# One-pass products of split values for the stick-breaking suffix sums of a two-layer decoder trunk

**Profiler page.** The page is one execution under the profiler, slowest core; times in us unless marked ns, Lnnn a source line. Parts: engine busy times, 40 slices in busy tenths (PEclk is TensorE's granted clock), DMA queues, the critical chain, the costliest instruction groups (busy, mean ns, idle before and its releaser), DMA issues.

```text
span 1659.9 us, 23894 instructions
## 1 busy us (share of the span) xinstructions
PE 1630.4 (98%) x7892; PEld 1340.8 (81%) x7892; DVE 1388.6 (84%) x1679; ACT 1122.3 (68%) x1393; POOL 109.4 (7%) x209
## 2 busy tenths in 40 slices
PE   8999999999999999999999999999999999999997
PEld 6877778888879778888888888888888888888885
DVE  6868777787677666889989989989989989989987
ACT  4666554443455564678778778778778778778785
POOL 0030010000002101720000000000000000000000
PEclk9999999999999999999999999999999999999999
DMA  9975547777559444699999999999999999999992
GB/s 380 360 277 196 211 164 295 302 269 266 199 223 386 153 153 153 238 380 357 360 373 365 359 374 363 362 369 362 376 368 371 361 369 364 355 371 368 368 376 112
DMA packets 74014, 514.85 MB, mean 310 GB/s; under 512 B 9108, under 2 KB 10333, under 8 KB 12254
## 3 DMA queue, kind: packets, MB, share of 16 engines
q1 hardware_dynamic: 72226, 508.64, 80.3%
q0 software_dynamic: 1152, 4.19, 0.7%
q10 hardware_dynamic: 572, 1.18, 0.2%
HBM read 511.88 MB, written 2.11 MB: 310 GB/s over the span
## 4 chain that ended last, share of the span: by engine, by line
PE 87%; DVE 5%; ACT 4%; issue 3%; POOL 1%; DMA 0%; DVEq 0%; ACTq 0%; POOLq 0%
PE ps L1464 26%; PE ps L1466 26%; PE ps L1465 26%; DVE wlo L333 2%; PE ps L1763 2%; ACT whi L325 1%; ACT vals L741 1%; DVE raw L342 1%; PE ps L1624 1%; DVE qk L1061 1%; PE ps L1937 0%; PE ps L1486 0%; PE ps L1510 0%; PE ps L1964 0%; PE ps L1644 0%
## 5 line engine op out<-in xcount | busy, mean ns | idle before, releaser
L333 DVE TENSOR_TENSOR wlo<-raw,whi 128x1024 fp32r<-128x1024 f32 x864 | 1011.4, 1221 | 148.0 <-ACT whi L325 147.6
L325 ACT ACTIVATE whi<-raw 128x1024 fp32r<-128x1024 f32 x864 | 863.8, 1053 | 205.5 <-PE ps L1466 197.6
L1464 PE MATMUL ps<-whi,hhi 128*128 128x512 f32 x1552 | 617.6, 398 | 3.1 <-DVE wlo L333 3.1
L1466 PE MATMUL ps<-wlo,hhi 128*128 128x512 f32 x1552 | 605.2, 390 | 0.0
L1465 PE MATMUL ps<-whi,hlo 128*128 128x512 f32 x1552 | 604.8, 390 | 0.0
L1464 PEld LDWEIGHTS ps<-whi,hhi 128*128 128x128 f32 x1552 | 291.4, 188 | 68.0 <-DVE wlo L333 4.8
L1466 PEld LDWEIGHTS ps<-wlo,hhi 128*128 128x128 f32 x1552 | 291.3, 188 | 62.4
L1465 PEld LDWEIGHTS ps<-whi,hlo 128*128 128x128 f32 x1552 | 291.7, 188 | 59.6 <-issue 2.1
L1464 PE MATMUL ps<-whi,ohi 128*128 128x512 f32 x432 | 173.3, 401 | 1.1 <-DVE olo L996 1.1
L1466 PE MATMUL ps<-wlo,ohi 128*128 128x512 f32 x432 | 168.9, 391 | 0.0
L1465 PE MATMUL ps<-whi,olo 128*128 128x512 f32 x432 | 168.4, 390 | 0.0
(11 more groups left out here) (229 smaller groups left out, 1124.8 us busy)
## 6 DMA issues: line engine op xcount, KB each, us to landing
raw<-in_w_moe SPq DMA_DIRECT2D x336, 1024.0 KB, 6.8
raw<-in_w_pre_moe SPq DMA_DIRECT2D x98, 1024.0 KB, 4.9
raw<-in_w_mod_units SPq DMA_DIRECT2D x48, 1024.0 KB, 7.2
x<-in_x SPq DMA_DIRECT2D x2, 512.0 KB, 4.2
bias<-dist_scratch SPq DMA_DIRECT2D x1, 1024.0 KB, 8.6
xn_rows<-wide ACTq DMA_DIRECT2D x2, 512.0 KB, 4.6
out<-x SPq DMA_DIRECT2D x1, 512.0 KB, 2.6
out<-x SPq DMA_DIRECT2D x2, 256.0 KB, 2.0
```

What stands on the lines that cost most here:

```text
L325: nc.scalar.activation(whi[:, home(s), part], raw[:, slot(s), part], ACT.Copy).then_inc(hi_done, 1)
L333: nc.vector.tensor_tensor(wlo[:, home(s), part], raw[:, slot(s), part], whi[:, home(s), part].bitcast(F32), ALU.subtract).then_inc(lo_done, 1)
L1464: nc.tensor.matmul(out, a_hi, b_hi, start=first, stop=False, **kw)
L1466: return nc.tensor.matmul(out, a_hi, b_lo, start=False, stop=last, **kw)
```

**Starting point.**

- Median of 3 runs: 1660.44 us (1660.09 to 1663.1)
- Profiled execution: 1661.65 us, span 1659.9 us
- TensorE busy: 98% of the span
- VectorE busy: 84%
- ScalarE busy: 68%
- GpSimd busy: 7%
- Granted TensorE clock, mean: 0.996
- 80 to 130 us (attention of layer 0): TensorE, VectorE, ScalarE busy: 50.00, 34.57, 29.31 of 50 us
- 500 to 560 us (attention of layer 1): the same: 60.00, 41.82, 34.82 of 60 us

**Computes.**

```python
z = jnp.einsum('bhqd,bhkd->bhqk', qi, k).astype(jnp.float32) * scale
mask = kpos[None, :] < qpos[:, None]
log_1m = jnp.where(mask, -jax.nn.softplus(z), 0.0)
suffix = lax.cumsum(log_1m, axis=3, reverse=True) - log_1m
att = jnp.where(mask, jnp.exp(jax.nn.log_sigmoid(z) + suffix), 0.0)
return jnp.einsum('bhqk,bhkd->bhqd', att.astype(v.dtype), v)
```

**Change tried.** VectorE makes two fp32r parts of each masked pair (`sums_split`): a rounded copy and the remainder, in tiles that lie in `ohi` and `olo`, which the second branch's heads use later. It does so at the start of the unit in which TensorE takes the sums, ahead of that unit's `stream_lo`. The triangle and the minus ones get fp32r copies once, near the start. TensorE then waits for the split instead of the mask, and takes two fp32r products with the triangle and two with the minus ones in place of one fp32 product with each.

```diff
+        lm_hi = ohi[:, 4:7, :].rearrange("p k t -> p (k t)").rearrange("p (s n) -> p s n", s=2)
+        lm_lo = olo[:, 4:7, :].rearrange("p k t -> p (k t)").rearrange("p (s n) -> p s n", s=2)
...
+        lowerR = sb("lowerR", [P, P], F32R)
+        nonesR = sb("nonesR", [P, P], F32R)
...
+                def sums_split(p):
+                    at_p = at2[:, p % 2, :, :]
+                    for s in range(2):
+                        links[0] += 1
+                        dve.wait_ge(sb_lm, 8 * l + 2 * p + s + 1)
+                        nc.vector.tensor_copy(lm_hi[:, s, :], at_p[:, s, :]).then_inc(dve_link, 1)
+                    for s in range(2):
+                        dve.wait_ge(dve_link, links[0] - 1 + s)
+                        nc.vector.tensor_tensor(lm_lo[:, s, :], at_p[:, s, :], lm_hi[:, s, :].bitcast(F32), ALU.subtract)\
+                            .then_inc(lm_split, 1)
...
                 for u in range(MIX_UNITS - 2):
                     if u == 25:
                         merged_lo(1)
+                    for a in range(4):
+                        if STEP_AT[a + 1] // 2 == u:
+                            sums_split(a)
                     if u > 1 if l else u >= FIRST - LEAD:
                         stream_lo(dve, base + u + LEAD)
                     attention(2 * u)
...
+            for whole, part in ((lower, lowerR), (nones, nonesR)):
+                nc.vector.tensor_copy(part[:], whole[:]).then_inc(onepass, 1)
...
                         if p < 4:
-                            pe.wait_ge(sb_lm, 8 * l + 2 * p + s + 1)
-
-                            nc.tensor.matmul(z[:, 0:384], lower[:], at2[:, p % 2, s, :], start=False, stop=True,
-                                             skip_group_check=True)
-                            nc.tensor.matmul(z[:, P:S], nones[:], at2[:, p % 2, s, S:384], start=False, stop=True,
-                                             skip_group_check=True).then_inc(arg_done, 1)
+                            pe.wait_ge(lm_split, 8 * l + 2 * p + s + 1)
+                            for part in (lm_hi[:, s, :], lm_lo[:, s, :]):
+                                nc.tensor.matmul(z[:, 0:384], lowerR[:], part, start=False, stop=True,
+                                                 skip_group_check=True)
+                            for part in (lm_hi[:, s, S:384], lm_lo[:, s, S:384]):
+                                ins = nc.tensor.matmul(z[:, P:S], nonesR[:], part, start=False, stop=True,
+                                                       skip_group_check=True)
+                            ins.then_inc(arg_done, 1)
```

More of the change, by code:

```diff
@@ L207, in build @@
         const = sem("const")
+        onepass = sem("onepass")
+        lm_split = sem("lm_split")
         relx_set = sem("relx_set")
@@ L1601, in scores @@
                 def scores(p):
+                    if p == 0:
+                        pe.wait_ge(onepass, 2)
                     for s in range(2):
```

**After the run.** The kernel needs nearly the same time, 0.25% less.

The changed kernel takes 1656.93 us (median of 20 runs, 1655.81 to 1660.35), the kernel before 1661.39 us beside it (20 runs). The ratio is 0.9975, with a 95% interval of 0.9968 to 0.9981: 0.25% faster, about 4.2 us.

A forecast was written before the change was run, and what follows sets the result against it. TensorE, busy 98% of the span, was taken to bound the kernel. Shorter products saving 4.7 to 6.4 us, less 1.4 us of waits, gave 3.3 to 5.0 us saved: 1656.6 us forecast, range 1654.0 to 1661.5 us.

The forecast's parts named there:

- The waits: TensorE waiting for VectorE's split: 0.6 us each at layer 0's second and fourth pair, some 0.2 us in layer 1; 1.4 us.
- the products: One-pass suffix-sum products on TensorE save 0.29 to 0.40 us for each of 16 head products, 4.7 to 6.4 us.
- The triangle: Per head on TensorE, two one-pass products of 384 columns take 0.35 us against fp32's 0.64 us: 0.29 us less.
- The minus ones: Per head on TensorE, two one-pass 128-column products take 0.11 to 0.22 us against fp32's 0.22 us; no row existed.
- slow case: 128-column one-pass products 0.22 us each, mask waits delaying TensorE 0.5 us at eight pairs: about 1664.5 us; slower by over 0.2%: 0.11.
- VectorE's slack: Beyond the 1.4 us of waits, VectorE has room for the split's added work, four 384-column operations per pair of heads.

**Why the prediction was right.**

The forecast was 1656.6 us, in a range of 1654.0 to 1661.5 us; measured were 1656.93 us against 1661.39 us, ratio 0.9975 (0.9968 to 0.9981). The mechanism was right: shorter products on the engine that bounds the kernel, less two waits in layer 0. The waits were put too high, and the products brought only what stood near the low end of their forecast.

**The main cause.** TensorE, busy 98% of the span, spends less time on the suffix sums. From the first sum of a pair of heads to the next scores took 1.83 us in fp32 and takes 1.18 us with four one-pass products a head: 0.65 us at the first pair, which would be 5.2 us for 8 pairs. With VectorE's split left in and the products put back to fp32, the kernel took 1662.12 us against 1661.13 us before, ratio 1.0002 (0.9993 to 1.0011): without the shorter products no gain shows. Against that kernel the two attention stretches of TensorE, from the first pair's sums to the scores behind the fourth, are 5.00 us shorter. That is under 5.2 us mainly because the third pair of layer 1 took 1.32 us where the others that didn't wait took 1.18 or 1.19 us; the cause of that is open.

**The triangle** was forecast at two products of 0.17 us in place of 0.64 us. In the trace the first advances in 0.17 us and the second in 0.18 us, for the first head of a pair; for the second head, right behind the minus ones, it is 0.23 and 0.17 us. At the first head one fp32 product thus costs about as much as 3.7 one-pass products (0.64 over 0.175). The Trainium skill, page "FP8 and Floating Point Precision", section "TensorE Precision Notes", says that true fp32 takes 4 passes through the array; by that rule the ratio would be 4, and the trace comes near it with 3.7 at the first head; at the second it is 3.2 (0.64 over 0.20). With one pass for the triangle alone and the minus ones in fp32 the kernel took 1659.04 us, ratio 0.9980 (0.9971 to 0.9989), and 3.55 of the 3.92 us that the two attention stretches gained against the kernel before are there already.

**The minus ones**, 128 columns, were the open term: the forecast was 0.11 to 0.22 us for two one-pass products, and its slow case 0.22 us for each. At the first head they advance in 0.06 and 0.11 us, 0.17 us together against 0.21 us in fp32. So they run fast, but they bring little: with the minus ones in fp32 a pair took 1.25 us, with all products in one pass 1.18 us.

**The waits** were forecast for the second and fourth pair of layer 0, since VectorE comes to their split only behind a whole unit's work. They came just there, and at the first and third pair, where VectorE waits for GpSimd's masks, TensorE had no idle time before the sums. Here a term of the sum was mis-sized: 0.6 us each in the forecast, 1.2 us in layer 0, where the kernel with the split but fp32 products took 0.97 us longer than the kernel before; and 0.2 us in layer 1, where it took 0.11 us longer. What was too high is the estimate of 1.35 us from the start of the split to the first head's parts, three operations at 0.45 us: the two casts take 0.61 us together and a subtraction 0.55 us, so the first head's are ready after 1.08 us (at the second pair the split begins at 93.11, and the first subtraction runs from 93.64 to 94.19). TensorE's first product there started 0.36 us late and the one behind it another 0.11 us, so the pair lost 0.47 us in place of 0.6 us. With the split of these two pairs moved ahead of the dot products that stood before it on VectorE, the stretch of layer 0 took 36.24 us in place of 37.18 us: 0.94 us, which is what the waits cost.

**VectorE's slack** for the rest held: its busy time rose by 7.64 us in the 50 us around layer 0's attention (34.57 to 42.21), and between the two attention stretches the time is the same, 397.28 and 397.32 us.

The sum by the trace is 5.00 us for the products less 1.08 us for the waits, 3.92 us, against 4.7 to 6.4 less 1.4 us in the forecast. Set against the middle of that span, 5.55 us, both terms were too high, and their errors took each other off in part; that the forecast of 1656.6 us came within 0.4 us of the time is partly luck. The forecast also was not sure of a gain: it gave 0.43 to a time within 0.2% of before, and the measured 0.25%, with an interval of 0.19 to 0.32%, lies close to that bound. Whole runs show about 4.2 us with an interval of 3.2 to 5.3 us (0.0019 to 0.0032 of 1661.39 us); the trace of a single execution can't say more of the difference.

**What to carry to other kernels.**

Where TensorE bounds the kernel, an fp32 product of many columns is worth splitting: two one-pass products of 384 columns took 0.35 to 0.40 us in place of 0.64 us, while for 128 columns it was 0.17 in place of 0.21 us. Two products are enough here because the other operand needs no remainder: the triangle holds only 0 and -1, the second matrix only -1. The price of the split is less the work on VectorE, which had room here, than its place in that engine's order: look at what stands ahead of it, and compare its end with the start of the consumer in the trace. Idle time in brackets can understate a wait; the distances between starts, against the same place without the wait, give it whole (0.59 against 0.23 us up to the product that waited, and 0.28 against 0.17 us behind it, with 0.21 us shown).

**What was not expected of the hardware.**

GpSimd's masks on the log terms run faster when VectorE runs no weight remainder beside them, and the split has that effect at one pair. The timeline of GpSimd in the changed kernel, at the first and second pair of layer 0 (four masks each):

```profile
79.15 1.14 POOL L1352 TENSOR_SCALAR_AFFINE_SELECT at<-at 128x128 f32<-128x128 f32 x4 [69.67 <-DVE at L974]
...
87.62 3.00 POOL L1352 TENSOR_SCALAR_AFFINE_SELECT at<-at 128x128 f32<-128x128 f32 x4 [0.72 <-DVE at L974]
```

At the first pair VectorE stands at the split and waits only 0.18 us for each head; the four masks take 1.14 us. At the second it goes on with the weight remainders (88.01 to 90.39), and four masks of the same size take 3.00 us. In the kernel before the first pair's also took 3.00 us, from 78.93, beside a weight remainder that began at 79.24. But its third pair's (from 100.37) took 1.03 us without any split, as its next weight remainder began only at 102.11; in layer 1 the times before were 1.03, 3.00, 1.04 and 3.00 us, and after 1.14, 3.00, 1.14 and 3.00 us. Nor does GpSimd gain on the whole: its later masks often take longer (the four from 83.65 took 1.40 us before, those from 83.86 take 3.04 us now), and its busy time rose from 109.4 to 113.3 us. The Trainium skill, page "SBUF — State Buffer", states in the section "SBUF: two separate sides" that a VectorE operation with two inputs in SBUF and a GpSimd operation that reads SBUF exclude each other for a whole instruction. The rows agree: the remainder has two such inputs and takes 1.22 us, and four masks take 1.9 us longer beside it. The rows of the casts' line show how long VectorE was idle ahead of them (microseconds in total, times):

```profile
L1005 DVE CAST ohi<-at x16: 345/356/424, 79.7 to 550.7; 128x384 fp32r<-128x384 f32 x16
its engine sat idle before it (us, times) until:
  POOL at L1352: 1.4, 8
```

So VectorE's waiting for masks, which the forecast's slow case let cost TensorE 0.5 us at each of eight pairs, was eight waits of 0.18 us, two at each of four pairs, and TensorE started those pairs' sums without idle time.
